# All later modulation dot products in the attention stage, two a step, none in the projections' stage

### What is the reference?

```python
mod_lat = jax.nn.silu(c) @ w_ada[l] + b_ada[l]
shift1, scale1, gate1, shift2, scale2, gate2 = [m[:, None, :] for m in jnp.split(mod, 6, axis=-1)]
h = _rmsnorm(x, norm1_g) * (1.0 + scale1) + shift1
proj = h @ w_in                                # q, k, v, Hyena inputs, gates
...                                            # attention, Hyena, merge of the branches
x = x + gate1 * (merged @ w_out)
h2 = _rmsnorm(x, norm2_g) * (1.0 + scale2) + shift2
x = x + gate2 * (jnp.square(jax.nn.relu(h2 @ w_up)) @ w_down)
```

### What was edited?

The sixteen dot products of the projections' stage, with their loads and tiles, go; the attention stage makes all 32, two at the end of each step, still with the one tile `wa`, loaded again by GpSimd's queue after each dot product.

```diff
--- before.py
+++ after.py
@@ -117,7 +117,6 @@
 
 
 ADA_FIRST = 2 * KD
-ADA_INPUTS = 2 * KD
 RAW, SLOTS = 3, 4
 AHEAD = SLOTS - 1
 SPLIT_EARLY = 4
@@ -758,23 +757,13 @@
     UNITS = input_units()
     N = len(UNITS)
     OWN_AT = [j for j, (kind, _) in enumerate(UNITS) if kind != "u"]
-    AB = 3
-    REST = ADA_INPUTS
     TURN_AT = {0: IN_START + 2, 1: IN_START + 3} | {n: UNITS.index(("u", n)) + 3 for n in range(IN_START, U_ALL)}
     TURN = {j: n for n, j in TURN_AT.items()}
-    MODS = {}
-    left = REST
-    for j in range(IN_START, N):
-        some = min(left, 2 if UNITS[j][0] == "u" else j % 2 if UNITS[j - 1][0] != "u" else 0)
-        MODS[j] = range(REST - left, REST - left + some)
-        left -= some
-    MODS[N - 1] = range(MODS[N - 1].start, REST)
     with stage(nc, "ip") as st:
         w_hi, w_lo = ([x[:, s] for s in range(SLOTS)] for x in (g.w_hi, g.w_lo))
         conv, folded = ([st.sb(f"{x}{s}", [P, L]) for s in range(2)] for x in ("conv", "folded"))
         turned_sb = [st.sb(f"turned{s}", [P, 2 * HT, P]) for s in range(2)]
         mask_own = st.sb("masko", [P, S])
-        wa, prod = [st.sb(f"wa{s}", [P, D]) for s in range(AB)], st.sb("prod", [P, D])
         gates, x2 = st.sb("gates", [P, 2 * KD, OW]), st.sb("x2", [P, CHT, OW])
         u2, other = ([st.sb(f"{x}{s}", [P, S]) for s in range(2)] for x in ("u2", "other"))
         q, swp = st.sb("q", [P, HEADS, OW]), st.sb("swp", [P, HEADS, OW])
@@ -782,12 +771,11 @@
         cw, cw_in, cw_out = (st.sb(n, [P, 3 * CHT, 4]) for n in ("cw", "cwin", "cwout"))
         own_bank = [st.bank(f"o{i}") for i in range(2)]
         turn_bank = [st.bank(f"t{i}") for i in range(2)]
-        ada_in = [st.sem(f"ada_in{s}") for s in range(AB)]
         turned_out = [st.sem(f"turned_out{s}") for s in range(2)]
         (const_in, cw_cut, unit_mm, middle, left_done, conv_done, turned, moved, own_sum,
-         half_out, sigm, u2_done, x2_mid, x2_left, x2_done, spill, ada_dot, swp_in, q_cosed, q_rot, q_h, q_l) = st.sems(
+         half_out, sigm, u2_done, x2_mid, x2_left, x2_done, spill, swp_in, q_cosed, q_rot, q_h, q_l) = st.sems(
             "const_in cw_cut unit_mm middle left_done conv_done turned moved own_sum "
-            "half_out sigm u2_done x2_mid x2_left x2_done spill ada_dot swp_in q_cosed q_rot q_h q_l")
+            "half_out sigm u2_done x2_mid x2_left x2_done spill swp_in q_cosed q_rot q_h q_l")
         block = st.block()
 
         def made(eng, j):
@@ -799,20 +787,10 @@
 
         @block.sync
         def _(sp):
-            def load_ada(n):
-                if n >= AB:
-                    sp.wait_ge(ada_dot, n - AB + 1)
-                sp.dma_start(wa[n % AB][:], g.d["w_adaT"][ADA_FIRST + n]).then_inc(ada_in[n % AB], 16)
-
             for dst, src in ((cw, g.d["conv"]), (mask_own, g.d["mask_own"]), (q_cos, g.d["q_cos"]), (q_sin, g.d["q_sin"])):
                 sp.dma_start(dst[:], src).then_inc(const_in, 16)
-            loaded = 0
             for j in range(SPLIT_EARLY + 1, N + AHEAD):
                 weights_load(sp, g, j)
-                at = j - RAW
-                while loaded < REST and (at >= N or loaded < min(REST, MODS[at].stop + 1)):
-                    load_ada(loaded)
-                    loaded += 1
             sp.wait_ge(x2_done, CHT)
             sp.dma_start(g.x2[:], x2[:]).then_inc(spill, 16)
             sp.wait_ge(sigm, 2 * KD)
@@ -946,14 +924,6 @@
 
         @block.vector
         def _(dve):
-            def modulation(n):
-                dve.wait_ge(ada_in[n % AB], 16 * (n // AB + 1))
-                if n:
-                    dve.wait_ge(ada_dot, n)
-                at = ADA_FIRST + n
-                dve.scalar_tensor_tensor(out=prod[:], in0=wa[n % AB][:], scalar=1.0, in1=g.silu[:], op0=ALU.mult,
-                                         op1=ALU.mult, accum_out=g.mod[:, at:at + 1]).then_inc(ada_dot, 1)
-
             def weigh(n):
 
                 u, c, to = g.u_bank[n % 2], conv[n % 2], folded[n % 2]
@@ -1016,8 +986,6 @@
                     weigh(at)
                 if j - 2 >= IN_START and UNITS[j - 2][0] == "x2":
                     own_weigh(UNITS[j - 2][1])
-                for x in MODS.get(j, ()):
-                    modulation(x)
                 if j == Q_LAST + 4:
                     dve.wait_ge(swp_in, 64)
                     for n in range(HEADS):
@@ -1029,7 +997,6 @@
                 if j == Q_LAST + 6:
                     dve.wait_ge(q_h, 1)
                     dve.tensor_tensor(g.q_lo[:], q[:], g.q_hi[:], ALU.subtract).then_inc(q_l, 1)
-            dve.wait_ge(ada_dot, REST)
             dve.wait_ge(q_l, 1)
 
 
@@ -1075,7 +1042,8 @@
     N = 2 * HEADS
     BEFORE = len(input_units())
     STEPS = ATT_UNITS + 1
-    LATER = ADA_U - ADA_FIRST - ADA_INPUTS
+    LATER = ADA_U - ADA_FIRST
+    EACH = LATER // ATT_UNITS
 
     UNIT_OF = {}
     for h in range(0, HEADS, 2):
@@ -1199,7 +1167,7 @@
             for n in range(LATER):
                 if n:
                     pool.wait_ge(ada_dot, n)
-                pool.dma_start(wa[:], g.d["w_adaT"][ADA_FIRST + ADA_INPUTS + n]).then_inc(ada_in, 16)
+                pool.dma_start(wa[:], g.d["w_adaT"][ADA_FIRST + n]).then_inc(ada_in, 16)
 
         @block.tensor
         def _(pe):
@@ -1437,7 +1405,7 @@
 
             def modulation(n):
                 dve.wait_ge(ada_in, 16 * (n + 1))
-                at = ADA_FIRST + ADA_INPUTS + n
+                at = ADA_FIRST + n
                 dve.scalar_tensor_tensor(out=wa[:], in0=wa[:], scalar=1.0, in1=g.silu[:], op0=ALU.mult, op1=ALU.mult,
                                          accum_out=g.mod[:, at:at + 1]).then_inc(ada_dot, 1)
 
@@ -1492,7 +1460,8 @@
                     lower_k(HEAD_IN[u])
                 if fill:
                     evacuate(fill[1])
-                modulation(u)
+                for n in range(EACH * u, EACH * (u + 1)):
+                    modulation(n)
             dve.wait_ge(ada_dot, LATER)
             dve.tensor_tensor(g.mod[:, ADA_FIRST:], g.mod[:, ADA_FIRST:], g.bada[:, ADA_FIRST:], ALU.add).then_inc(fin, 1)
             dve.wait_ge(fin, 1)
```

### What did one profiled run look like?

How to read it: one execution, slowest core, us unless ns; L and a number is a source line. 1 busy time by engine, 2 the same in 40 slices (tenths; PEclk the granted TensorE clock), 3 DMA queues, 4 the chain that set the end, 5 groups by cost and what they waited for, 6 DMA issues and landing times. The chain is left out here.

```text
span 1072.5 us, 13600 instructions; the slowest of 8 cores (1054.1 to 1072.5 us)
## 1 busy us (share of the span) xinstructions
PE 943.6 (88%) x5170; PEld 780.2 (73%) x5170; DVE 666.2 (62%) x1007; ACT 377.5 (35%) x611; POOL 105.1 (10%) x137
## 2 busy tenths in 40 slices
PE   7869999699899799898998977999799777699996
PEld 2314447588788688787887865888687777699996
DVE  4665846659564156656566556575666496799662
ACT  5400432434443123324232324111211364576540
POOL 0433300010000000000000000242133000000000
PEclk9888898788898899999999986889888898899998
DMA  8852652776544523232322243897578595477730
GB/s 242 267 182 74 198 200 97 262 229 204 190 136 131 191 78 94 70 108 84 96 77 70 74 138 114 252 274 222 138 235 272 212 311 186 127 243 242 268 105 27
DMA packets 57495, 180.19 MB, mean 168 GB/s; under 512 B 8342, under 2 KB 13944, under 8 KB 56920
## 3 DMA queue, kind: packets, MB, share of 16 engines
q1 hardware_dynamic: 45352, 133.60, 39.2%
q0 software_dynamic: 12080, 45.73, 13.7%
HBM read 156.74 MB, written 17.67 MB: 163 GB/s over the span
## 5 line engine op out<-in xcount | busy, mean ns | idle before, releaser
L2013 DVE TENSOR_TENSOR tl_wlo<-hy_raw,tl_whi 128x1024 fp32r<-128x1024 f32 x84 | 101.2, 1219 | 7.3 <-ACT tl_whi L1961 7.2
L142 DVE TENSOR_TENSOR sequence_wlo<-sequence_raw,sequence_whi 128x1024 fp32r<-128x1024 f32 x52 | 63.0, 1220 | 66.7 <-ACT sequence_whi L137 66.6
L1961 ACT ACTIVATE tl_whi<-hy_raw 128x1024 fp32r<-128x1024 f32 x84 | 87.8, 1054 | 18.6 <-PE tl_b L113 16.5
L137 ACT ACTIVATE sequence_whi<-sequence_raw 128x1024 fp32r<-128x1024 f32 x52 | 54.5, 1056 | 81.4 <-PE own_u L104 50.3
L102 PE MATMUL at_proj<-sequence_whi,sequence_hhi 128*128 128x256 f32 x224 | 67.1, 300 | 17.4 <-DVE at_v L1423 17.4
L1393 DVE TENSOR_REDUCE at_nmax<-at_s 86x1 f32<-86x1280 f32 x32 | 46.2, 1482 | 42.8 <-PE at_s L1263 42.8
L436 PE MATMUL st_b<-st_fold,st_tab 128*128 128x512 f32 x136 | 70.7, 680 | 1.5 <-POOL st_fold L327 1.1
L1342 ACT ACTIVATE at_e<-at_s,at_nmax 86x1280 f32<-86x1280 f32 x32 | 42.3, 1322 | 72.4 <-DVE at_nmax L1393 72.4
L111 PE MATMUL ip_o<-own_x,sequence_whi 128*128 128x348 f32 x224 | 46.7, 357 | 20.6 <-DVE ip_q L988 11.2
L103 PE MATMUL at_proj<-sequence_wlo,sequence_hhi 128*128 128x256 f32 x224 | 64.8, 289 | 0.0
L104 PE MATMUL at_proj<-sequence_whi,sequence_hlo 128*128 128x256 f32 x224 | 64.6, 288 | 0.0
(11 more groups left out here) (286 smaller groups left out, 2336.6 us busy)
## 6 DMA issues: line engine op xcount, KB each, us to landing
hy_raw<-in_w_tail SPq DMA_DIRECT2D x84, 512.0 KB, 4.7
hy_tab<-in_hy_tab POOLq DMA_DIRECT2D x48, 512.0 KB, 4.6
sequence_raw<-in_w_inputs SPq DMA_DIRECT2D x36, 512.0 KB, 5.3
st_ws<-in_w_mod SPq DMA_DIRECT2D x16, 512.0 KB, 4.9
ip_wa<-in_w_adaT SPq DMA_DIRECT2D x16, 512.0 KB, 5.4
sequence_raw<-in_w_kv SPq DMA_DIRECT2D x16, 512.0 KB, 4.2
at_wa<-in_w_adaT POOLq DMA_DIRECT2D x16, 512.0 KB, 4.2
s_spec<-st_ob SPq DMA_DIRECT2D x28, 256.0 KB, 3.2
```

The costliest lines, as they stand in the source:

```text
L137: act.activation(g.w_hi[:, j % SLOTS], g.raw[j % RAW][:], ACT.Copy).then_inc(g.hi_done, 1)
L142: pool.tensor_tensor(g.w_lo[:, j % SLOTS], g.raw[j % RAW][:], g.w_hi[:, j % SLOTS], ALU.subtract).then_inc(g.lo_done, 1)
L1961: act.activation(w_hi[j % SLOTS][:], raw[j % RAW][:], ACT.Copy).then_inc(hi_done, 1)
L2013: dve.tensor_tensor(w_lo[j % SLOTS][:], raw[j % RAW][:], w_hi[j % SLOTS][:], ALU.subtract).then_inc(lo_done, 1)
```

### What were the times without the change?

| | us |
|---|---|
| three runs | 1092.22, 1082.16, 1116.14 (median 1092.22) |
| the profiled execution, its own time | 1074.26 |
| its span, slowest core (core 3) | 1072.5 |
| busy in the span: PE, DVE, ACT | 943.6 (88%), 666.2 (62%), 377.5 (35%) |
| 180 to 355 us: PE, DVE busy of 175 | 150.05, 103.07 |
| 410 to 655 us: PE, DVE busy of 245 | 214.08, 147.04 |

### What did the forecast say?

The prediction took TensorE to hold the projections' stage and VectorE's in-order reload waits to delay attention. From about 1084 us, 33 + 8 - 6 = 35 us more gave 1119 us, between 1096 and 1142.

### Did it help?

Run time went up by 7.3%.

| | before | after |
|---|---|---|
| five runs each, median | 1092.22 us | 1162.75 us (1155.13 to 1173.01) |
| their ratio | | 1.0731, interval 1.066 to 1.0802 |
| timed again later, beside the kernel before | 1079.94 us | 1139.46 us, ratio 1.0583, interval 1.0529 to 1.0636 |
| projections' stage, first to last product with the core's own tokens, median of 8 cores | 163.3 us | 159.9 us |
| attention, first to last row maximum, median of 8 cores | 251.7 us | 322.1 us |

The kernel is slower by 5.8 to 7.3%. The stages, as medians of the eight cores, give 70 - 3 - 3 = 64 us, the second timing 60. All of the loss that the change brings lies in attention.

A forecast was written before the change was run, and what follows sets the result against it.

The forecast's parts named there:

- The projections' stage gives 6 us back, at best 13.: Projections' stage, held by TensorE: removing its dot products shortens TensorE's waits for gate sums and a weight tile, gaining 6-13 us.
- A step gets 5.7 us more of VectorE, 4.4 of it waiting.: Attention step end: the second dot waits for the one tile's reload, adding 5.7 us of VectorE, 4.4 idle.
- A pair of steps (one with value chunks, one with key chunks) hides 4.6 + 1.5 us of that and grows by 5.5.: Attention: of 11.4 us a pair, waits for scores (4.6) and key store (1.5) absorb some; six pairs add 33 us.
- What VectorE is late, TensorE is late.: Attention: TensorE already waited 15.6 us, 6 times, for VectorE's value copies behind the row maxima, so VectorE's lateness passes on.
- 33 + 8 = 41 us for attention: Attention's predicted growth: 33 us from six pairs of steps, 8 us from the last three steps, which have no projections.
- The strongest other side, slack that absorbs nearly all of it,: Attention waits absorb nearly all 5.7 us a step and the first stage returns 13 us: about 1080 us; no own chance.

### Why was the prediction wrong: the direction and the cause held, the size did not?

The change moved sixteen dot products of a 128x1024 tile with a vector from the projections' stage into attention, two a step with one tile that is loaded again between them. The prediction was 1119 us, between 1096 and 1142, or 35 us more than before. 1162.75 us was measured first. Timed again the change took 1139.46 us, which is inside the range only because the kernel before was faster in that timing too (1079.94 us, where the prediction started from 1084): it was 60 us or 5.8% more.

The main cause is VectorE's wait for the reload of the one tile: 16 waits, 74.8 us on core 3, against 1.0 us before. As VectorE works in order, the row maxima behind it come late. With the second dot product of each step made from the tile already there, all the work kept and only that reload left out, the kernel was 1.2% slower than before, not 5.8%, and attention 264.2 us, not 320.1 (251.7 before). The other way round, with the second dot product cut to 8 columns and the reload kept, it was still 4.5% slower.

**The projections' stage gives 6 us back, at best 13.** It gave 3: with this half of the change alone the kernel took 0.3% less. The two waits from which the 6 us were taken did not both belong to the dot products: of TensorE's 8.0 us for VectorE's gate sums on core 3, 7.1 stayed when the dot products were gone. ScalarE's waits for this stage's weight tiles did go, 7.7 us on core 3 before and none after, and by the median of the eight cores all of it together made these 3 us.

**A step gets 5.7 us more of VectorE, 4.4 of it waiting.** It holds: on core 3 the waits grew by 69.3 us and the work by 17.4 over the fifteen step ends up to the last row maximum, 5.8 a step, 4.6 of it waiting.

**A pair of steps (one with value chunks, one with key chunks) hides 4.6 + 1.5 us of that and grows by 5.5.** This is the step that failed. (Its own terms, 11.4 - 6.1, give 5.3, or 32 us for six pairs and not 33.) From the first row maximum to that of the first step without chunks, core 3 took 621.8 - 395.6 = 226.2 us before and 677.7 - 382.7 = 295.0 after; these are thirteen steps, so 10.6 us a pair. The slack before the scores did what was said: VectorE's wait for them fell from 42.8 to 15.1 us over attention. The 1.5 us of waiting for the DMA store of the keys were not slack. They were a second wait in its own right, and it grew, from 8.7 to 20.9 us over attention: the load for the next step is issued when the second dot product ends, now at the moment when the swaps and the store of the keys go out, and the store landed after 4.9 us instead of 2.3. Held back until the keys were rotated, that load gave 15 us of the loss back, and the store landed after 2.3 us again. On this core the growth is among the largest: by the median of the eight cores that wait rose from 9 to 19 us. The Trainium skill, "DMA: Bandwidth & Descriptors", section "Issuing engines are not separate DMA queues", says that transfers issued by different engines run on the same 16 DMA engines and interleave; this trace agrees, in so far as a store on SyncE's queue slowed beside a load on GpSimd's.

**What VectorE is late, TensorE is late.** This held, but the prediction had no price for what TensorE's gaps do to its clock. Before, core 3 was granted 0.97 through attention; after, 0.84, with 0.50 and 0.63 behind the two gaps of 3.4 and 4.3 us of a pair. With one of the two gaps of a pair filled by products that nobody reads, the clock behind it stayed at 1.00 and attention was 10.9 us shorter; VectorE's wait for value chunks fell from 39.2 to 29.3 us, below the 30.9 before. The Trainium skill, "TensorE: Matmul & The Clock Gate", section "HAM oscillation — how this bites in real kernels", describes the same for a matmul loop that waits for transfers: it is throttled again in the wait and begins each burst cold. Here the waits are for other engines, with 0.50 granted behind them. What the other gap of a pair costs in this way no run measured.

The account of VectorE on core 3, first to last row maximum, closes: reload waits +69.3, dot products +17.4, wait for scores -27.7, for the key store +12.2, for value chunks of a slower TensorE (30.9 to 39.2) +8.3, exponentials and splits of weights and keys -6.1 (19.9 to 16.9, 2.6 to 0, 0.5 to 0), together 73.4 of the 73.8 us. Against this the prediction had 33 + 8 = 41 us for attention. The store, from 9 us hidden to 12 added, and the 8.3 of the slow TensorE are 29 of the 33 us that are missing. The rest is the sum of smaller misses both ways.

```profile
DVE at_v L1423 <- PE at_proj L104: 30.9, 7, 5.8
DVE at_v L1391 <- PE at_proj L104: 39.2, 7, 7.4
```

These are the two rows of the value chunks, before and after.

**The strongest other side, slack that absorbs nearly all of it,** did not come: once the scores' slack was used, nothing was left. The same shows on the added work: on top of the reload wait some 18 us of it cost 15 us of attention. Without the reload attention lost 12 us, but there VectorE's wait for the key store was 17.9 us on core 3, so less than 12 may be the work's.

One reading of the waits was tried and fell. TensorE's waits for ScalarE's copy of the turned half rose from 8.7 to 37.9 us, which looked like a way of its own; with ScalarE's order changed the time stayed at 1.058 of the kernel before, and the same wait stood in front of the key copy. It was a place where the lateness shows, not a source. Some 20 us of the first timing's 1162.75 us do not come from the changed stage: in its trace the two slowest cores, 6 and 7, took 444 and 447 us behind attention, where the other six took 422 to 425, at a granted clock of 0.82 to 0.83 against 0.91 to 0.94 (710 to 1110 us). Why the clock was lower on these two is open. Open too is how the cost of the reload divides between its wait and its traffic: no run kept the 32 loads without the wait, as a second tile would.

### What carries over to other kernels?

Two uses of one tile in a row, with a reload between, here put the whole time of the load (4.7 us a step) on the engine that uses it, and on an engine that works in order also in front of everything behind. The Trainium skill, "DMA: Bandwidth & Descriptors", section "Rules for kernel authors", says to issue a transfer early and to wait for it late; with one tile that can't be done for the second use, and here the reload cost 56 us of attention, where all the rest of the added work cost 12. When such a delay is set against idle time in a profile, count only idle time that the same engine's lateness shortens: a wait for a transfer ends when the transfer does, and here a load moved in time made it longer, 8.7 to 20.9 us. And where the delayed chain ends on TensorE, add a price for its clock, here 1.6 us for each gap that was filled.

### What did the runs show of the hardware?

- Gaps of 3.4 and 4.3 us on TensorE were followed by 6.1 us at a granted clock of 0.50 and 4.6 us at 0.63; 32 products of 256 columns put into the second of them kept it at 1.00, and the kernel with more work was the faster one in that stage (309.2 us against 320.1).
- A 128 KB store that ran beside a 512 KB load from another queue landed after 4.9 us by the median of eight on core 3, 2.3 with the load held back; on the eight cores the medians were 3.5 to 5.1 us and 2.1 to 2.4.
- The row maxima, weight splits and dot products kept their median durations on core 3 (1,480 and 1,479, 1,219 and 1,219, 1,214 and 1,222 ns before and after): beyond the added work VectorE lost its time to waits.
